# Halved weights that start on a multiple of 128 bytes, with the columns left 96 bytes past one

### What does this kernel compute?

```python
def even_mixer(h, ...):            # the other mixers have the same frame
    aq, ak, av, af, bq, bk, bv = split_cols(h @ w_in, EVEN_SPLITS)
    ...
    return o @ w_out

def conv_ffn(h, w_in, conv_w, conv_b, w_out):
    u = h @ w_in
    u = lax.conv_general_dilated(u, conv_w[:, None, :], ...) + conv_b
    g, v = jnp.split(u, 2, axis=-1)
    return (jax.nn.silu(g) * v) @ w_out
```

### Which lines change?

Two unused tensors are allocated. The first, 8 floats (32 bytes) per partition, stands between `raw` and `whi`: the eight buffers of halved weights, which began 96 bytes past a multiple of 128 bytes, now begin on one, and since each is 4096 bytes long and each block's row 512 bytes, so does every block. The second, 24 floats (96 bytes), stands behind `wlo`, so that what is allocated later moves by 128 bytes in all and keeps its place relative to multiples of 128. The columns that the matmuls stream stay 96 bytes past such multiples. No instruction is added, removed or reordered.

```diff
     raw = [sb(whole, f"raw{i}", [P, KD, P]) for i in range(RAW)]
+    sb(whole, "pad", [P, 8])
     whi = [sb(whole, f"whi{i}", [P, KD, P], F32R) for i in range(CUT)]
     wlo = [sb(whole, f"wlo{i}", [P, KD, P], F32R) for i in range(CUT)]
+    sb(whole, "pad", [P, 24])
     loaded = [sig(f"w_loaded{i}", True) for i in range(RAW)]
```

### Where does the old version spend its time?

How to read it: one execution, slowest core, us unless ns; L and a number is a source line. 1 busy time by engine, 2 the same in 40 slices (tenths; PEclk the granted TensorE clock), 3 DMA queues, 4 the chain that set the end, 5 groups by cost and what they waited for, 6 DMA issues and landing times. The chain is left out here.

```text
span 2248.7 us, 34288 instructions
## 1 busy us (share of the span) xinstructions
PE 2132.5 (95%) x12714; PEld 1717.5 (76%) x12714; DVE 1211.0 (54%) x1920; ACT 860.7 (38%) x1349; POOL 985.0 (44%) x522
## 2 busy tenths in 40 slices
PE   7998888999999999899889999999999889999998
PEld 6767766788788888787668888888676668888887
DVE  5466445777217761414763777711696654777501
ACT  5454234333223332332564333322324743333332
POOL 5232013344434444376544444444465634444442
PEclk9999998999999999999899999999999989999999
DMA  5210012233332333243003233233332013333332
GB/s 157 57 52 22 13 39 81 84 100 96 94 94 84 99 97 94 79 132 85 20 20 94 87 99 93 84 102 104 79 86 65 1 39 94 94 93 93 95 97 88
DMA packets 347241, 179.15 MB, mean 80 GB/s; under 512 B 20859, under 2 KB 344182, under 8 KB 347006
## 3 DMA queue, kind: packets, MB, share of 16 engines
q1 hardware_dynamic: 346476, 175.47, 27.3%
q10 hardware_dynamic: 370, 2.20, 0.3%
q0 software_dynamic: 288, 0.03, 0.0%
HBM read 175.54 MB, written 2.13 MB: 79 GB/s over the span
## 5 line engine op out<-in xcount | busy, mean ns | idle before, releaser
L313 POOL TENSOR_TENSOR wlo<-raw,whi 128x1024 fp32r<-128x1024 f32 (+3 forms) x347 | 791.1, 2282 | 1081.5 <-ACT whi L877 612.4
L326 PE MATMUL banks<-xhi,whi 128*128 128x512 f32 x1672 | 661.7, 396 | 5.1 <-DVE cb L1051 3.9
L328 PE MATMUL banks<-xhi,wlo 128*128 128x512 f32 x1672 | 652.4, 390 | 0.0
L327 PE MATMUL banks<-xlo,whi 128*128 128x512 f32 x1672 | 652.2, 390 | 0.0
L326 PEld LDWEIGHTS banks<-xhi,whi 128*128 128x128 f32 x1672 | 315.0, 188 | 76.7 <-issue 8.7
L327 PEld LDWEIGHTS banks<-xlo,whi 128*128 128x128 f32 x1672 | 314.9, 188 | 68.0 <-issue 3.6
L328 PEld LDWEIGHTS banks<-xhi,wlo 128*128 128x128 f32 x1672 | 314.7, 188 | 66.3
L976 ACT ACTIVATE cb<-banks,conv 128x512 f32<-128x512 f32 x152 | 117.9, 778 | 441.8 <-DVE banks L1040 441.8
L877 ACT ACTIVATE whi<-raw 128x1024 fp32r<-128x1024 f32 (+2 forms) x208 | 204.9, 989 | 182.1 <-DMA raw<-in_ffn_w_out_dram 78.1
L326 PE MATMUL banks<-ghi,whi 128*128 128x512 f32 x608 | 237.6, 391 | 5.5 <-POOL wlo L313 5.5
L328 PE MATMUL banks<-ghi,wlo 128*128 128x512 f32 x608 | 237.2, 390 | 0.0
(11 more groups left out here) (478 smaller groups left out, 2554.3 us busy)
## 6 DMA issues: line engine op xcount, KB each, us to landing
raw<-in_ffn_w_in_dram SPq DMA_DIRECT2D x88, 512.0 KB, 3.9
raw<-in_w_ffn_up_dram SPq DMA_DIRECT2D x64, 512.0 KB, 4.1
raw<-in_w_ffn_down_dram SPq DMA_DIRECT2D x32, 512.0 KB, 3.8
raw<-in_ev_w_in_dram SPq DMA_DIRECT2D x25, 512.0 KB, 4.0
raw<-in_ffn_w_out_dram SPq DMA_DIRECT2D x32, 384.0 KB, 3.6
raw<-in_ffn_w_out_dram SPq DMA_DIRECT2D x32, 320.0 KB, 3.2
raw<-in_od_w_in_dram SPq DMA_DIRECT2D x20, 512.0 KB, 3.8
raw<-in_w_in_dram SPq DMA_DIRECT2D x16, 512.0 KB, 3.9
```

The costliest lines, as they stand in the source:

```text
L313: return pool.tensor_tensor(wlo[c][:, 0:n, :], raw[b][:, 0:n, :], whi[c][:, 0:n, :].bitcast(F32), ALU.subtract)
L326: pe.matmul(acc, whi[b][:, k, :], hi(k), start=first and k == 0, stop=False)
L327: pe.matmul(acc, whi[b][:, k, :], lo(k), start=False, stop=False)
L328: mm = pe.matmul(acc, wlo[b][:, k, :], hi(k), start=False, stop=last and k == n - 1)
```

### What were the times without the change?

| | before |
|---|---|
| time, median of 2 executions | 2250.89 us (2249.9 to 2251.87) |
| profiled execution, span | 2248.7 us |
| PE busy | 2132.5 us (95%), 12714 matmuls |
| PEld busy | 1717.5 us (76%) |
| DVE busy | 1211.0 us (54%) |
| ACT busy | 860.7 us (38%) |
| POOL busy | 985.0 us (44%) |
| ScalarE rounding one full tile into whi (L877), median | 1044 ns |
| HBM read over the span | 175.54 MB, 79 GB/s |

### What did the forecast say?

The prediction took TensorE to bound the kernel where the change acts. With pace unchanged and writers hidden, it summed 2251 us less the odd microsecond of waits to 2249 us, range 2215 to 2257 us.

### Faster or slower?

Slower: a run takes 1.9% more time than it did.

| | before | after |
|---|---|---|
| time, median of 2 executions | 2250.89 us (2249.9 to 2251.87) | 2292.01 us (2287.53 to 2296.48) |
| ratio | | 1.0188, 95% interval 1.0164 to 1.0212 |
| profiled execution: time, span, mean granted clock | span 2248.7 us, 0.975 | 2287.53 us, span 2285.7 us, 0.980 |

The account below looks back on a forecast made before the run.

Parts of the forecast that it names:

- Where the work is bound: Feed-forward up-projection matmuls: TensorE bounds the kernel, about 1550 us of the 2248.7 us span at 0.227 us per matmul.
- The writers are hidden: ScalarE writing whi (1.04 us) and GpSimd writing wlo (2.4 us) hide under 5.4 us of matmuls per full tile.
- The pace stays, because the 512 columns stream from where they did: Three-pass matmuls: 0.227 us apart as before; the 188 ns weight load leaves some 39 ns of each period free.
- The way to slower: Weight and column reads at differing offsets clash 8 ns per matmul: 55 us more, 2306 us; over 2% slower 0.05.
- The way to faster: Weights' crooked start costs 13.4 ns per matmul; rounding it saves 92 us, to 2159 us; over 2% faster 0.16.

### Why was the prediction wrong?

The prediction was 2249 us (2215 to 2257), no change as the likeliest case, with a chance of 0.79 for staying within 2%. The kernel took 2292.01 us, 35 us above that range and 1.0188 times the time before (1.0164 to 1.0212). The ratio lies just under 2% and its interval reaches across; it lies far from no change.

**The main cause.** In the three passes over each weight block (high weights with high and low columns, low weights with high columns) a matmul starts 233.3 ns after the one before it instead of 226.7 ns, because the change moved the halved weights out of step with the columns that are streamed while they are loaded. Before, all of them began at the same offset modulo 512 bytes. The change moved the weights by 32 bytes, the columns allocated behind them (ghi, hi) by 128 and the ones at the right end (xhi) by none, so the distances from weights to columns became 96 and -32 bytes. About 7470 matmuls in the steady stream lost 48.0 us; the profiled spans differ by 37.0 us, and some 11 us the other way stand beside a better granted clock in the profiled execution of after. The loss exists only at the granted clock of 2.4 GHz: in the stretches at 1.2 GHz the starts are 427 ns apart before and after. Two runs show that it is the distance: with the weights left in place and only the columns moved to the same distances, the kernel took 2292.48 us (ratio 1.0188); with the weights on multiples of 128 bytes, as in the change, and all columns a multiple of 256 bytes from them, it took 2247.40 us (ratio 0.9983).

**Where the work is bound: right.** TensorE streams without waiting over most of the kernel; in the stretch from 600 to 900 us it is busy 298.82 of 300 us before and after.

**The writers are hidden: right.** ScalarE and GpSimd need 1047 ns and 2.40 us for a full tile at the new addresses as at the old (1044 ns and 2.40 us), and TensorE's idle time before the ghi group stays at 5 us.

**"The pace stays, because the 512 columns stream from where they did": wrong, and the step that failed.** It put a change of the pace at nothing, since a load's 188 ns leave 39 ns of the period of 227 ns free. The load's recorded time indeed did not change (188 ns), but the pace went to 233.3 ns: a load that runs under a stream can delay the stream without getting longer in the record. With the low half of the weights (wlo) alone moved by 32 bytes, the time from start to start grew most at the pass that runs while wlo is loaded, from 226.7 to about 239 ns.

The Trainium skill bears on this in "SBUF — State Buffer", section "Who interferes with whom": it gives TensorE two independent read ports, one for the moving operand and one for the weights, and names the pair shared by VectorE and GpSimd as the only place of contention. By that rule a weight load would not slow the stream wherever the buffers lie. The runs differ: moving buffers alone changed the pace, between 226.7 and 234.5 ns. Where in the memory or in TensorE the two reads meet, none of the runs shows.

**The way to slower: the right mechanism, undervalued.** The prediction named it as its strongest way to slower (weights and columns now differ in their offset, and if their reads then clash for 8 ns in each of 6840 matmuls, 55 us come on top, 2306 us) and gave slower by over 2% a chance of 0.05. The 8 ns came from no row. Measured are 48.0 us over 7470 matmuls, 6.4 ns each, so the size was close, by luck. What could have been read off the allocation beforehand is that every distance was 0 modulo 512, a special state that any move of one side alone would end; that was an argument for more weight on slower, and for a range that reaches above 2257 us.

**The way to faster: did not show.** The 13.4 ns by which the pace of 226.7 ns exceeds 512 columns at one per cycle of 2.4 GHz (213.3 ns) were suspected to be the price of the weights' start off a multiple of 128 bytes. With weights and columns all on multiples of 128 bytes and in step the pace is 226.7 ns as before, so the start is not their cause. (The rows that the prediction cited for equal offsets, 396 and 391 ns, show durations and no offsets.) The surplus is not there at 1.2 GHz, where 512 cycles are 426.7 ns and the starts are 427 ns apart; what it is at 2.4 GHz stays open. In "TensorE: Matmul & The Clock Gate", section "Back-to-back issue gap", the Trainium skill gives for N = 512 columns an isolated gap of N/2.4 + 2.5 ns, about 216 ns, and a sustained spacing of about 131 ns; the trace agrees with neither, its lowest steady pace at 2.4 GHz being 226.7 ns for these float32r passes.

**What stays open.** That the read of the weights and the read of the columns collide in one part of the memory is an inference from the dependence on distance. With only wlo moved the kernel took 2289.51 us; that this one load in three costs as much as all three is not explained. That the 11 us beside the granted clock are chance and no effect of the change is likely but not shown: the mean clock was 0.980 and 0.975 in the two executions after the change, and in further executions of the kernel before it ranged from 0.972 to 0.979.

### What carries over to other kernels?

Where TensorE reloads weights under every matmul, its pace can depend on the distance between the weight buffer and the streamed buffer, and a start on a multiple of 128 bytes on either side does not help by itself: keep the distance of every such pair at a multiple of 512 bytes, as before the change (256 did as well in the one run that tried it), and compare starts, not durations of loads, when a buffer has been added ahead of others. Two unused tensors of 32 and 96 bytes per partition, early and in the middle, cost 1.9% here in this way, and so did the same two with the 32 bytes at the other end of the memory. Slack beside a load in the profile does not show that the load leaves the stream alone.

### What did the runs show of the hardware?

- The pace of 128x512 float32r matmuls with a new 128x128 weight block each, at the granted clock of 2.4 GHz, by distance of columns and weights: 226.7 to 227.2 ns at 0 and 256 bytes modulo 512; 233.3 at 32, 229.7 at 64, 233.4 at 96, 232.7 at 384, 234.5 at 416, 233.5 at 448, 233.6 at 480. The values at 32, 64 and 96 are those with ghi, from 256 up those with xhi; no distance off 0 was tried with both. Every distance tried other than 0 and 256 was slower, by 3.0 to 7.8 ns against 226.7; only one pair, 0 and 256, tests that 256 is the modulus.
- At 1.2 GHz the distance costs nothing: the median from start to start in those stretches is 427 ns in all eight traces.
- The price is not proportional to the distance, and nearly the same whether one load in three is shifted or all (233.5 and 233.6 ns with xhi).
- The recorded duration of the weight loads, 188 ns, showed none of it. The modelled duration of the matmuls did, by about the same nanoseconds as the pace (396 to 402 ns with xhi).
